# Two residual blocks on one core: the token-mixing inputs split by halves, the first delta head loaded under the gate's projection, and six mixing buffers

## The chip, the cores and the metric

The kernel runs on 1 core of one Trainium2 chip. The metric is the device time of one execution in microseconds (us).

## The reference

Two residual blocks follow each other on `x` of 1024 tokens by 1024 channels, all float32.

The first block normalises `x` (RMS norm) and projects it to eight groups of 512 channels and sixteen gate columns. Four groups go to a neighbourhood attention with 8 heads on a 16 by 64 grid. The other four (dq, dk, dv, dz) go to a gated delta rule with 4 heads of 128 channels, run forwards and backwards in chunks:

```
qkv = silu(conv5(concat(dq, dk, dv)))             # q, k l2-normalised per head
a_mat = strict_lower((kb k^T) * decay) + I        # one matrix per chunk, head, direction
u, w = triangular_solve(a_mat, [v*beta, kb*exp(g)])
for each chunk:                                   # the recursion, state S is 128 x 128
    v_new = u - w S
    o     = (q*exp(g)) S + intra v_new
    S     = S*exp(g_last) + (k*exp(g_last - g))^T v_new
o = rmsnorm(o_forward + o_backward) * dn_norm_w * silu(dz)
y = concat(attn * silu(az), o) @ w_out ;  x = x + y
```

The second block (stick-breaking attention with 8 heads, chunkwise retention with 4 heads, two gated branches, an output projection) takes the result.

## The kernel before

**One order written ahead.** `schedule()` is a planner: small generators (streams) put items such as `("g", b, t, k)` (one of 8 contraction steps of tile `t` of block `b` of a projection) into one list, `plan.items`, by modelled costs (`work`) and modelled engine clocks. Each engine then walks this one list and emits its own part of each item, with semaphore waits. So an instruction that waits on TensorE (PE), ScalarE (ACT), VectorE (DVE), GpSimd (POOL) or in SyncE's queue of transfers (SP) holds back all that stands behind it in the list on that engine. A stream has a rank; those of a lower rank are served first.

**Stage x.** The blocks `dn0` to `dn3` (dq, dk, dv), `na0` to `na3` (attention) and `dz` (the delta gate, `X_LAST`) are projections of `x`. A product in float32 is made of three matmuls on a high and a low part: `HH`, `HL` for the tokens (128 x 8 x 1024: contraction step, then token), `WH` for the weights (10 or 11 slots of 1024 columns). The weights come from HBM into one of 8 buffers `RAW` and are split by ACT and DVE (item `w`). `dz` is made of eight tiles of 128 tokens; the last pair of attention heads (`na3`) is worked off between its matmuls. ACT moves each tile to `TM[:, 2]`; after tiles 3 and 7 the item `zs` takes the silu of half of it on ACT (L2228, with a table load before and one after), scales it on POOL (L2933) and stores it to `dz_d`.

**The delta inputs.** Earlier, q, k, v after the convolution were stored to `dnc_d`, the matrices of the chunks to `lt_d`, the inverses of their 32 x 32 diagonal blocks to `vi_d`, `xb_d`, `xe_d`, and the intra-chunk scores to `at_d`. The space of `HH`, `HL` and `WH` is needed for them, so they come back when the stage is over. Per head `h`, by SP: `dl` (q and k, v, and `LT`: 0.5 + 0.5 + 0.5 + 1 MB at L1684 to L1686, the first two of them in one transfer), `dv` (the inverse, 1 MB, with `XB` and `XE`, L1698 to L1701), `dt` (1 MB, L1712). All wait for `x_read()`, the last matmul of `dz`. Head 0 uses `H0` (the space of `HH`), head 1 `H1` (that of `HL`), heads 2 and 3 `TM[:, 0]` and `TM[:, 1]`, with `TM[:, 2]` and a part of `WK` for their inverses. Head 2's `dv` and `dt` also wait for `c_zst`, the end of both stores of the gate.

**Per head on the engines.** `d2`: 4 groups of transposes (L1747) that turn v and k. `e0` to `e3`: the levels that join the diagonal inverses to the full 128 x 128 inverse, first 32 x 32 products (L1950 to L1963), then 64 x 64 ones (L1969, L1976), each followed by a copy on ACT or DVE, in two banks of PSUM. On PE every `d2` and every level waits for `c_dl` (the head's q, k and v). Then the recursion in 8 steps, both directions side by side: `r0` (L1992, L1995, then DVE), `r1` (L2011, then ACT), `r2` (L2018, L2023, then DVE). `f1` and `f2` (L2380 and L2751 to L2770) norm and gate the head's output. Streams: `pre` (d2) and `levels` have rank 1 for heads 0 and 1 and rank 2 for heads 2 and 3, `recursion`, `gate` and `finish` rank 0.

**Mixing.** `st mxd h` transposes head h's output for the projection by `w_out`; `ld mix t` (L1723, L1724) loads 128 tokens of the attention's output and its gate into one of 3 buffers, `mz` multiplies them on POOL (L2972), `st mix t` transposes them. `mix_turn` starts when both `f1(0)` and `f1(1)` are planned. Then `wo0`, the first half of the projection by `w_out`, begins. Its weights are items `w` 72 to 79; the first three are split during the recursion, the rest after it.

Of the kernel before, what the change touches and what calls it, by code (L numbers as in the profile page):

```python
# [293 lines left out]
def work(item):  # L294
# [41 lines left out]
    if kind == "rm":  # L336
# [74 lines left out]
def schedule():  # L411
# [373 lines left out]

    plan.spawn(solve())
    for name in X:
# [6 lines left out]
        if name == "dz":  # L794
            plan.drain(has("da", 1))
            plan.spawn(gate_side())
        if name == "na1":
            plan.drain(has("co", 3, 2))
# [72 lines left out]
    def finish(h):  # L871
# [5 lines left out]
        yield has("r2", 1, 7)  # L877
# [6 lines left out]
    def mix_in():  # L884
# [3 lines left out]
        for n in range(8):  # L888
            if n == 3:
# [5 lines left out]
    def mix_turn():  # L895
        for h in range(2):
            yield has("f1", h)
        free_banks()
        plan.spawn(mix_load())
        for t in range(8):  # L900
# [3 lines left out]
            st("mix", t, (0,))  # L904
            yield

    def mix_load():
        plan.both(*(("ld", "mix", n) for n in range(3)))
        for t in range(5):
            yield has("st", "mix", t, 0)  # L910
            put("ld", "mix", t + 3)

    plan.spawn(share())
    for h in range(4):
# [4 lines left out]
        plan.spawn(finish(h))  # L919
    plan.spawn(mix_turn(), 3)  # L920
# [216 lines left out]
def build(nc, x, x_t, norm_w, w_in, gq, gk, rpb, conv_w, a_log, dt_bias, dn_w, w_out,  # L1137
# [4 lines left out]
    with ctx:  # L1142
# [27 lines left out]
        RAW = sb("RAW", [128, NRAW, 512])  # L1170
        TM = sb("TM", [128, 3, 4096])
# [4 lines left out]
        HHa = lent.enter_context(nc.sbuf_tensor("HH", [128, 8, 1024], F32R))  # L1176
        HLa = lent.enter_context(nc.sbuf_tensor("HL", [128, 8, 1024], F32R))
# [9 lines left out]
        def hh_hl(stage):  # L1187
            return (HHa, HLa) if stage == "x" else (HHb, HLb)

# [73 lines left out]
        SUB0, SUB1 = WHF[:, 3072:6144], WHF[:, 9216:11264]  # L1263
        DA = [H0[:, 0:4096], H1[:, 0:4096], TM[:, 0, :], TM[:, 1, :]]
        DB = [H0[:, 4096:8192], H1[:, 4096:8192], TM[:, 2, :], NAB]
# [22 lines left out]
        LT = [WHB[:, 0:2, :], WHB[:, 6:8, :], WHB[:, 2:9:6, :], LT3.rearrange("p (d c) -> p d c", d=2)]  # L1288
# [16 lines left out]
        ring_a, ring_z = ([SUB0[:, i * 512:(i + 1) * 512] for i in range(o, o + 3)] for o in (0, 3))  # L1305
# [173 lines left out]
        c_nz, c_ma = ([semaphore(f"{n}{i}") for i in range(m)] for n, m in (("c_nz", 2), ("c_ma", 3)))  # L1479
# [38 lines left out]
        def x_read():  # L1518

            b = X_LAST  # L1520
            return at["g", b, tiles_of(b)[-1], 7, "done"]

# [45 lines left out]
        def _(e):  # L1568
# [28 lines left out]
            for item in plan.items:  # L1597
# [73 lines left out]
                elif kind == "dl":  # L1671
                    h = a[0]
                    n, c0 = h // 2, h % 2 * 8
                    w.wait_ge(*x_read())
                    for cc, v in conv_stored(h):
                        w.wait_ge(cc, v)
                    w.wait_ge(c_pl, 64 * (n + 1))
                    if h >= 2:
                        w.wait_ge(c_mix[h - 2], 512)
                        w.wait_ge(c_nz[h - 2], 32)  # L1680
# [5 lines left out]
                    e.dma_start(LT[h], lt_d[n][:, :, c0:c0 + 8, :].rearrange("p d c k -> p d (c k)")).then_inc(c_vx[h], 16)  # L1686
                elif kind == "dv":
                    h = a[0]
                    n, c0 = h // 2, h % 2 * 8
                    w.wait_ge(*x_read())  # L1690
# [7 lines left out]
                    e.dma_start(DB[h][:, 0:2048].rearrange("p (d c) -> p d c", d=2),  # L1698
                                vi_d[n][:, :, c0:c0 + 8, :].rearrange("p d c k -> p d (c k)")).then_inc(c_vx[h], 16)
# [1471 lines left out]
```

## Time and profile before

| | |
|---|---|
| median of 3 runs | 2238.9 us (2236.53 to 2239.04) |
| the profiled execution | 2240.78 us, span 2238.9 us |
| PE busy | 2155.8 us (96%) |
| DVE, ACT, POOL busy | 1086.3, 943.1, 386.1 us |
| granted TensorE clock over the span | 0.981 of full speed |

The span goes from the first to the last instruction. The profile gives for each engine what it did and, where it sat idle, what released it; the granted clock is the share of full speed that TensorE was given. PE's share is that of its modelled busy time, an average over stages with different limits.

### The profile page before, as it was taken

What the parts mean: (1) busy time and instruction counts of PE and PEld (TensorE: products, weight loads), DVE (VectorE), ACT (ScalarE), POOL (GpSimd) and SP (SyncE); (2) the same over time, 40 slices, a digit from 0 to 9 for tenths busy, and PEclk for the clock granted to TensorE, in tenths of its full rate; (3) what the DMA queues carried; (4) which work ended last, traced back from release to release, by engine and by line L of the source; (5) the groups of instructions that cost most, each with busy time, mean ns of one, the idle gap of its engine ahead of it and who ended that gap; (6) DMA issues with size and microseconds to landing.
All of it is one profiled execution on the core that took longest, in us unless ns stands there. A gap on an engine that the chain in (4) does not pass through costs nothing.

```text
span 2238.9 us, 29041 instructions
## 1 busy us (share of the span) xinstructions
PE 2155.8 (96%) x11559; PEld 1775.5 (79%) x11559; DVE 1086.3 (49%) x2025; ACT 943.1 (42%) x1712; POOL 386.1 (17%) x594
## 2 busy tenths in 40 slices
PE   7999999997887999999999999999999999999998
PEld 5787777776886888887888788887888878888887
DVE  5776444431366334667456755546425242433441
ACT  4655454553463234655455645643132313232220
POOL 5011452563013010000000000005202020110011
PEclk9999999999797999999999999999999999999999
DMA  4455454433724221122111111012221212344222
GB/s 146 134 191 180 115 147 127 109 98 119 310 70 165 72 86 38 39 71 62 48 34 57 57 57 39 29 33 71 85 71 34 62 34 88 101 157 140 94 93 86
DMA packets 169672, 209.76 MB, mean 94 GB/s; under 512 B 36320, under 2 KB 122816, under 8 KB 168000
## 3 DMA queue, kind: packets, MB, share of 16 engines
q1 hardware_dynamic: 148848, 140.71, 20.3%
q0 software_dynamic: 20688, 67.19, 9.4%
q8 instruction: 91, 1.49, 0.3%
q14 instruction: 45, 0.37, 0.1%
HBM read 150.41 MB, written 53.77 MB: 91 GB/s over the span
## 4 chain that ended last, share of the span: by engine, by line
PE 90%; DVE 3%; ACT 2%; DMA 2%; issue 2%; POOL 1%; SPq 1%; DVEq 0%; POOLq 0%; ACTq 0%
PE PS L1787 14%; PE PS L1789 13%; PE PS L1788 13%; PE PS L1781 9%; PE PS L1783 9%; PE PS L1782 9%; PE PS L1747 5%; PE PS L2073 3%; PE PS L2052 3%; PE PS L1882 2%; PE PS L2105 1%; PE PS L2118 1%; DMA WHF<-xe_d 1%; PE PS L1859 1%; DVE WH L2502 1%
## 5 line engine op out<-in xcount | busy, mean ns | idle before, releaser
L1787 PE MATMUL PS<-WH,HH 128*128 128x512 f32 x1344 | 549.5, 409 | 5.1 <-DVE WK L2557 5.1
L1789 PE MATMUL PS<-WH,HL 128*128 128x512 f32 x1344 | 527.3, 392 | 0.0
L1788 PE MATMUL PS<-WH,HH 128*128 128x512 f32 x1344 | 526.5, 392 | 0.0
L1781 PE MATMUL PS<-HH,WH 128*128 128x512 f32 (+1 forms) x976 | 399.1, 409 | 15.5 <-DVE WH L2502 12.1
L1783 PE MATMUL PS<-HH,WH 128*128 128x512 f32 (+1 forms) x976 | 383.1, 393 | 0.0
L1782 PE MATMUL PS<-HL,WH 128*128 128x512 f32 (+1 forms) x976 | 382.5, 392 | 0.0
L1787 PEld LDWEIGHTS PS<-WH,HH 128*128 128x128 f32 x1344 | 254.2, 189 | 61.4 <-issue 8.0
L1789 PEld LDWEIGHTS PS<-WH,HL 128*128 128x128 f32 x1344 | 253.8, 189 | 55.7
L1788 PEld LDWEIGHTS PS<-WH,HH 128*128 128x128 f32 x1344 | 254.9, 190 | 44.5
L2502 DVE SCALAR_TENSOR_TENSOR WH<-RAW,WK,WH 128x512 fp32r<-128x512 f32 (+2 forms) x248 | 183.5, 769 | 198.6 <-ACT WH L2127 198.2
L1781 PEld LDWEIGHTS PS<-HH,WH 128*128 128x128 f32 (+1 forms) x976 | 183.4, 188 | 54.2 <-DVE WH L2502 13.3
L2127 ACT ACTIVATE TM<-PS 128x512 f32<-128x512 f32 (+3 forms) x229 | 122.1, 545 | 238.4 <-PE PS L1789 148.7
L1783 PEld LDWEIGHTS PS<-HH,WH 128*128 128x128 f32 (+1 forms) x976 | 182.9, 187 | 41.4
L1782 PEld LDWEIGHTS PS<-HL,WH 128*128 128x128 f32 (+1 forms) x976 | 183.5, 188 | 35.9
L2127 ACT ACTIVATE WH<-RAW,WK 128x512 fp32r<-128x512 f32 (+2 forms) x248 | 167.3, 704 | 71.1 <-PE PS L1783 52.7
L2887 POOL DMA_DIRECT2D sig_d<-WK x32 | 17.6, 550 | 535.9 <-DVE WK L2573 535.9
L2555 DVE TENSOR_TENSOR WK<-TM 128x256 f32<-128x256 f32 x64 | 27.2, 425 | 167.6 <-ACT TM L2127 167.0
L1747 PE MATMUL PS<-WK,TM 128*128 128x128 f32 x584 | 87.8, 278 | 12.1 <-DVE TM L2836 6.2
L1747 PEld LDWEIGHTS PS<-WK,TM 128*128 128x128 f32 x584 | 71.8, 143 | 30.4 <-DVE TM L2836 7.2
L2127 ACT ACTIVATE WK<-PS,WK 128x512 f32<-128x512 f32 (+2 forms) x94 | 50.7, 565 | 100.6 <-PE PS L1747 98.5
L2814 DVE TENSOR_TENSOR_SCAN WK<-WK 128x639 f32<-128x639 f32 (+4 forms) x64 | 86.2, 1347 | 0.2
L2127 ACT ACTIVATE HH<-PS 128x512 fp32r<-128x512 f32 x64 | 35.5, 596 | 101.8 <-PE PS L1747 101.7
(316 smaller groups left out, 2895.5 us busy)
## 6 DMA issues: line engine op xcount, KB each, us to landing
RAW<-in_w_in SPq DMA_DIRECT2D x200, 256.0 KB, 3.2
RAW<-in_w_out SPq DMA_DIRECT2D x32, 256.0 KB, 3.6
sig_d<-WK POOLq DMA_DIRECT2D x32, 256.0 KB, 2.5
WK<-sig_d POOLq DMA_DIRECT2D x32, 256.0 KB, 3.2
WK<-in_rpb POOLq DMA_DIRECT2D x16, 480.0 KB, 4.7
RAW<-in_w_in SPq DMA_DIRECT2D x32, 192.0 KB, 5.3
dnc_d<-TM SPq DMA_DIRECT2D x12, 512.0 KB, 4.0
TM<-dnc_d SPq DMA_DIRECT2D x10, 512.0 KB, 4.8
```

The lines of the kernel that those rows point to most:

```text
L1747: return e.transpose(o, i, ident[b:b + p, b:b + p] if p < 128 else ident)
L1781: e.matmul(ps, wh, hh, start=k == 0, stop=False)
L1782: e.matmul(ps, wh, hl, start=False, stop=False)
L1783: mm = e.matmul(ps, wl, hh, start=False, stop=k == 7)
L1787: e.matmul(ps, hh, wt[:, 0:width], start=k == 0, stop=False)
L1788: e.matmul(ps, hh, wt[:, 512:512 + width], start=False, stop=False)
L1789: mm = e.matmul(ps, hl, wt[:, 0:width], start=False, stop=k == 7)
L2052: mm = e.matmul(PS[:, z0 + c:z0 + c + n], chunk(L["q"], i), L["k"][:, c:c + n], start=True, stop=not last)
L2073: mm = e.matmul(bank(tb, 128), turned(h)[:, j, :], tokens(sb_buf(h))[:, j, 256:384], start=j == 0, stop=j == i)
L2127: return e.activation(o, i, ACT.Copy) if scale is None else e.activation(o, i, ACT.Copy, scale=scale)
L2502: stt(out=hl[:, 512:512 + width], in0=r, scalar=g, in1=hi, op0=ALU.mult, op1=ALU.subtract).then_inc(*w.sig(*item, "lo"))
L2814: e.tensor_tensor_scan(P, one.to_broadcast([128, (i + 1) * 128 - 1]), P, 0.0, ALU.mult, ALU.add).then_inc(*w.step())
```

## The change

The inputs of stage x lie by halves of the tokens, `[128, 2, 8, 512]`, so that the first 512 tokens of `HH` and of `HL` are free when the fourth of the eight tiles of `dz` has been made (`half_read`). Head 0 now takes these two halves, head 1 the other two. Head 0's five groups of loads are asked for after that tile and not after the last; head 2's q, k and v as soon as the attention's heads of its buffer are stored. `LT` moves from `dl` to `dv`, which goes first, and the levels on PE wait for `dv` alone. `pre` and `levels` still begin after the last matmul of `dz`. The mixing has six buffers, two of them in `EXT`, a new one, and in `LT3`; `mix_load` and `mix_gate` are streams of their own that begin when the last levels are done; the transposes `st mix` come after `st mxd 0`. Two more weight tiles of `wo0` are split ahead of the end of the recursion. The planner's costs of the three loads are new.

```diff
-        "dl": [("bus", 7500), ("dma", 2000)],
-        "dv": [("bus", 4000), ("dma", 2000)],
-        "dt": [("bus", 3000), ("dma", 2000)],
+        "dl": [("bus", 4000), ("dma", 2000)],
+        "dv": [("bus", 6200), ("dma", 2000)],
+        "dt": [("bus", 2600), ("dma", 2000)],
...
+    def share_half():
+        yield has("g", X_LAST, 3, 7)
+        for kind in ("dv", "dl", "dt"):
+            plan.aside(kind, 0)
+            yield
+    def share_pair():
+        yield has("nw", 2)
+        yield has("nx", 2)
+        plan.aside("dl", 2)
...
     def share():
         yield has("g", X_LAST, 7, 7)
-        plan.both(*((kind, h) for h in range(2) for kind in ("dl", "dv")), ("dt", 0), ("dt", 1))
+        plan.both(("dv", 1), ("dl", 1), ("dt", 1))
         yield has("zs", 1)
-        plan.both(("dl", 2), ("dv", 2), ("dt", 2))
+        plan.both(("dv", 2), ("dt", 2))
         yield has("nw", 3)
-        plan.both(("dl", 3), ("dv", 3), ("dt", 3))
+        plan.both(("dv", 3), ("dl", 3), ("dt", 3))
     def pre(h):
+        yield has("g", X_LAST, 7, 7)
         yield has("dl", h)
...
     def levels(h):
-        yield has("dl", h)
+        yield has("g", X_LAST, 7, 7)
         yield has("dv", h)
...
     def gate(h):
...
-        if h >= 2:
-            yield has("f2", h - 2)
+        yield has("f2", h - 2) if h >= 2 else has("dt", 3)
...
     def finish(h):
...
-        yield has("r2", 1, 7)
+        yield has("f1", 1)
         free_banks()
...
     def mix_in():
...
-            if n == 3:
+            if n == 5:
                 yield has("r2", 2, 7)
                 yield has("r2", 3, 7)
...
     def mix_turn():
+        yield has("f1", 1)
+        free_banks()
+        yield has("st", "mxd", 0, 1)
+        for t in range(8):
+            yield has("mz", t)
+            st("mix", t, (0,))
+            yield
+
+    def mix_load():
+        yield has("e3", 3, 1)
+        yield has("dt", 3)
+        plan.both(*(("ld", "mix", n) for n in range(3)))
         for h in range(2):
-            yield has("f1", h)
-        free_banks()
-        plan.spawn(mix_load())
+            yield has("r2", h, 7)
+        plan.both(*(("ld", "mix", n) for n in range(3, 6)))
+        for t in range(2):
+            yield has("st", "mix", t, 0)
+            put("ld", "mix", t + 6)
+
+    def mix_gate():
         for t in range(8):
             yield has("ld", "mix", t)
             put("mz", t)
             yield
...
-        HHa = lent.enter_context(nc.sbuf_tensor("HH", [128, 8, 1024], F32R))
-        HLa = lent.enter_context(nc.sbuf_tensor("HL", [128, 8, 1024], F32R))
+        HHa = lent.enter_context(nc.sbuf_tensor("HH", [128, 2, 8, 512], F32R))
+        HLa = lent.enter_context(nc.sbuf_tensor("HL", [128, 2, 8, 512], F32R))
...
-        DA = [H0[:, 0:4096], H1[:, 0:4096], TM[:, 0, :], TM[:, 1, :]]
-        DB = [H0[:, 4096:8192], H1[:, 4096:8192], TM[:, 2, :], NAB]
+        DA = [H0[:, 0:4096], H0[:, 4096:8192], TM[:, 0, :], TM[:, 1, :]]
+        DB = [H1[:, 0:4096], H1[:, 4096:8192], TM[:, 2, :], NAB]
...
-                    w.wait_ge(c_dl[h], 32)
                     if kind == "d2":
+                        w.wait_ge(c_dl[h], 32)
```

## Rows read from the trace of the kernel before

**Rows 1.** The page, part 2: PE's busy tenths in 40 slices of 56 us.

```profile
PE   7999999997887999999999999999999999999998
```

**Rows 2.** Waits of PE from 540 to 600 us, then from 590 to 711.7 us: total, times, longest.

```profile
PE PS L1950 <- DMA WHF<-xe_d: 8.2, 2, 4.6
PE PS L1747 <- DMA H<-dnc_d: 6.9, 1, 6.9
...
PE PS L1747 <- DVE WK L2770: 6.4, 1, 6.4
PE PS L1992 <- DVE TM L2747: 3.7, 1, 3.7
```

**Rows 3.** Stretches: us, busy (x instructions) of PE, PEld, DVE, ACT, POOL, PEclk, DMA share, GB/s.

```profile
558.80:572.50 13.70, 13.19 (x236) 11.70 (x236) 3.75 (x7) 4.03 (x9) 1.79 (x2) 0.50 1.01 390
...
578.00:587.00 9.00, 8.62 (x149) 8.00 (x150) 2.10 (x5) 4.62 (x12) 0.00 (x0) 0.59 1.01 401
587.00:651.00 64.00, 60.77 (x880) 58.38 (x881) 37.32 (x105) 38.57 (x117) 4.36 (x6) 1.00 0.36 136
694.50:711.60 17.10, 7.38 (x33) 6.26 (x33) 13.84 (x19) 6.87 (x13) 6.41 (x5) 0.60 0.20 64
```

**Rows 4.** Timeline of PE: start us, us, what, idle before it in brackets.

```profile
543.93 0.39 PE L1789 MATMUL PS<-WH,HL 128*128 128x512 f32 x1
551.23 2.98 PE L1747 MATMUL PS<-WK,H 128*128 128x128 f32 x12 [6.91 <-DMA H<-dnc_d]
558.84 0.23 PE L1950 MATMUL PS<-RAW,WHF 32*32 32x32 f32 x1 [4.63 <-DMA WHF<-xe_d]
...
571.41 1.11 PE L1747 MATMUL PS<-WK,H 128*128 128x128 f32 x4
576.09 0.23 PE L1950 MATMUL PS<-RAW,WHF 32*32 32x32 f32 x1 [3.57 <-DMA WHF<-xe_d]
...
578.92 1.06 PE L2011 MATMUL PS<-H 128*128 128x128 f32 x4
...
672.36 1.20 PE L1992 MATMUL PS<-WHF,TM 128*128 128x128 f32 x4 [3.72 <-DVE TM L2747]
...
677.54 0.61 PE L2011 MATMUL PS<-WHF,TM 128*128 128x128 f32 x4
...
711.61 0.78 PE L1787 MATMUL PS<-WH,HH 128*128 128x512 f32 x1
```

**Rows 5.** Pieces of the chain of work: start us, us, what.

```profile
628.59 1.83 PE PS L1976 x32
...
632.84 0.45 PE PS L2011 x4
```

**Rows 6.** Timeline of ACT: the gate's tiles 3 and 7, the silu, the first level.

```profile
514.47 0.67 ACT L2127 ACTIVATE TM<-PS,WK 128x512 f32<-128x512 f32 x1
...
544.36 0.69 ACT L2127 ACTIVATE TM<-PS,WK 128x512 f32<-128x512 f32 x1 [4.75 <-PE PS L1789]
...
548.28 1.28 ACT L2229 ACT_TABLE_LOAD   x1
...
559.94 1.54 ACT L2127 ACTIVATE WHF<-PS 32x256 f32<-32x256 f32 x4 [5.09 <-PE PS L1951]
```

**Rows 7.** Timeline of POOL, its transfers included.

```profile
469.77 8.13 POOL L2887 DMA_DIRECT2D mix_d<-TM  x16 [0.35 <-POOL TM L3005]
...
553.34 0.82 POOL L2887 DMA_DIRECT2D dz_d<-TM  x1 [0.50 <-POOL TM L2933]
565.71 1.88 POOL L2887 DMA_DIRECT2D WK<-dz_d  x2 [11.54 <-DMA dz_d<-TM]
...
709.46 1.27 POOL L2972 TENSOR_TENSOR WHF<-WHF 128x512 f32<-128x512 f32 x1 [10.70 <-DMA WHF<-z_d]
```

**Rows 8.** Timeline of SP's queue: the instruction that issues each transfer.

```profile
544.35 0.33 SPq L1684 DMA_DIRECT2D H<-dnc_d  x1
...
587.58 2.25 SPq L1712 DMA_DIRECT2D WK<-at_d  x1
```

More of the change, by code:

```diff
@@ L903, in mix_turn @@
             yield
[L904 to L911, printed above, removed]
     plan.spawn(share())
@@ L919, in schedule @@
         plan.spawn(finish(h))
+    plan.spawn(mix_load(), 3)
+    plan.spawn(mix_gate(), 3)
     plan.spawn(mix_turn(), 3)
@@ L1304, in build @@
         area = Area(base)
-        ring_a, ring_z = ([SUB0[:, i * 512:(i + 1) * 512] for i in range(o, o + 3)] for o in (0, 3))
+        ring_az = [(m[:, i * 512:(i + 1) * 512], m[:, j * 512:(j + 1) * 512])
+                   for m, i, j in ((EXT, 0, 1), (LT3, 0, 1), (LT3, 2, 3), (SUB0, 0, 3), (SUB0, 1, 4), (SUB0, 2, 5))]
         h2 = [area.take(1024) for _ in range(3)]
@@ L1478, in build @@
         c_vg = [semaphore(f"c_vg{g}") for g in range(4)]
-        c_nz, c_ma = ([semaphore(f"{n}{i}") for i in range(m)] for n, m in (("c_nz", 2), ("c_ma", 3)))
+        c_nz, c_ma = ([semaphore(f"{n}{i}") for i in range(m)] for n, m in (("c_nz", 2), ("c_ma", 6)))
         c_zero, c_pk, c_pg, c_pl, c_pa, c_mt, c_im = (
@@ L1521, in x_read, with half_read @@
             return at["g", b, tiles_of(b)[-1], 7, "done"]
+        def half_read():
+            return at["g", X_LAST, 3, 7, "done"]
         def na_read():
@@ L1717, in _ @@
                         for h in range(2):
[L1718 removed]
+                            if 3 <= n < 6:
+                                w.wait_ge(*at["r2", h, 7, "oc"])
                             w.wait_ge(c_mix[h], 512)
                             w.wait_ge(c_nz[h], 32)
[L1721 to L1725 removed]
+                        if 1 <= n < 3:
+                            w.wait_ge(*at["e2", 3, 1, "q"])
+                        if n >= 6:
+                            w.wait_ge(*at["st", "mix", n - 6, 0, "t"])
+                        mix, z = ring_az[n % 6]
+                        e.dma_start(mix, mix_d[n * 128:(n + 1) * 128, 0:512]).then_inc(c_ma[n % 6], 16)
+                        e.dma_start(z.rearrange("p (g k) -> p g k", g=4),
+                                    z_d[:, n * 128:(n + 1) * 128, :].rearrange("g p k -> p g k")).then_inc(c_ma[n % 6], 16)
                         continue
@@ L1785, in _ @@
                         ps = bank(m, width)
-                        hh, hl = HH[:, k, t * 128:(t + 1) * 128], HL[:, k, t * 128:(t + 1) * 128]
+                        hh, hl = (tokens_of(m, stage_of(b), k, t * 128, 128) for m in (HH, HL))
                         e.matmul(ps, hh, wt[:, 0:width], start=k == 0, stop=False)
@@ L2162, in _ @@
                     w.wait_ge(c_x[k], 16)
-                    copy(HHa[:, k, :], xin(k)).then_inc(*w.sig(*item, "hi"))
+                    copy(HHa[:, :, k, :], by_half(xin(k))).then_inc(*w.sig(*item, "hi"))
                 elif kind == "xq":
@@ L2176, in _ @@
                     if stage == "mix":
-                        for h in range(2):
-                            w.wait_ge(*at["f1", h, "ss"])
+                        w.wait_ge(*at["st", "mxd", 0, 1, "t"])
                     if stage == "mxd":
+                        w.wait_ge(*at["f1", 1, "ss"])
                         copy(HHb[:, 4 + t, half * 512:(half + 1) * 512], bank(place[item][0])).then_inc(*w.sig(*item, "hi"))
@@ L2970, in _ @@
                     t = a[0]
-                    w.wait_ge(c_ma[t % 3], 32 * (t // 3 + 1))
-                    e.tensor_tensor(ring_a[t % 3], ring_a[t % 3], ring_z[t % 3], ALU.mult).then_inc(*w.sig(*item, "o"))
+                    mix, z = ring_az[t % 6]
+                    w.wait_ge(c_ma[t % 6], 32 * (t // 6 + 1))
+                    e.tensor_tensor(mix, mix, z, ALU.mult).then_inc(*w.sig(*item, "o"))
                 elif kind == "dg":
```

44 lines of the change are left out of this document (23 added, 21 removed).

## The prediction

> **What bounds the kernel now.** I read the busy tenths first. TensorE (PE) is at nine tenths in nearly every slice of 56 us; behind the start, the slices that fall short are three in a row, the eleventh to the thirteenth, 560 to 728 us [rows 1]. So the kernel is bound by PE, and the change, which removes no product, can only win where PE stands idle or runs at the low clock. The waits of PE name the places [rows 2], and its timeline puts them in order [rows 4].
>
> The gate's projection ends at 544.3 us. PE then waits 6.9 us for the first loads of a delta head, 4.6 us for head 0's inverse and 3.6 us for head 1's (8.2 us the two together), 15.1 us in all [rows 2, 4]. Head 0's recursion begins at 578.9 us, 34.6 us behind the projection, and the output projection `wo0` at 711.6 us [rows 4]. That stretch is 711.6 - 544.3 = 167.3 us long.
>
> What work is in it, at the full clock? A group of one product for both directions takes 0.45 us [rows 5]. The recursion has 8 steps of four heads: `r1` and the output half of `r2` 32 times each, the state half 28 times, `r0` two groups 28 times, together 148 groups or 66.6 us. Transposes (16 groups of `d2`, 8 of `mxd`, 8 of `mix`, by the same 0.45) make 14.4 us. A head's levels: from 558.8 to 572.5 us PE was busy 13.19 us at a granted clock of 0.50, three transposes of about 1.1 us among it, which leaves 9.9 us, or 5 at the full clock; the 64 x 64 products alone show 1.83 us per level at the full clock [rows 3, 4, 5]. Four heads: 20 us. Sum 101 us. So 66 us of the 167 are lost, and they lie at both ends: in the middle (587 to 651 us) PE is busy 60.8 of 64 us at clock 1.00, while the clock is 0.50 from 558.8 to 572.5, 0.59 until 587, and in 694.5 to 711.6 us PE is busy 7.4 of 17.1 us at 0.60 [rows 3].
>
> **The change part by part.**
>
> *Head 0's loads under the gate's projection.* They are 1.5 + 2 + 0.3 + 1 = 4.8 MB. The rate with all DMA engines busy is 390 to 401 GB/s [rows 3], so 12 to 13 us. The fourth tile of the gate is moved by ScalarE (ACT) at 514.5 us [rows 6], which bounds its matmuls; the loads then land by some 532 us, 12 us ahead of the end of the projection. SP's queue issues nothing between 487 and 544 us but waits for this projection, so a wait for its half holds nothing back [rows 8]. The matmuls under it read what has been split already. Cost nothing, if these 12 us of cover hold; without them each us late comes back as a wait. Head 2's q, k, v (1.5 MB, 4 us) wait for a store that began at 469.8 us and took 8 us to issue [rows 7], so they go out about 488 us. Cost nothing.
>
> *Levels wait for the inverse alone, `LT` with it.* Head 1's `dv` is now 2.4 MB and first in the queue after 544.35 us: 6.2 us at 390 GB/s, with a latency bounded by the first wait (1.5 MB landed in 6.9 us, so 2.9 over 4.0), lands near 553.5 us instead of 576 [rows 3, 4, 8]. That is beside head 0's levels. Costs nothing.
>
> *What is late next.* All 15 us of waiting do not turn into work. At 544.4 us ACT moves the last gate tile, loads a table, takes the silu and loads a table again; it is free at 549.6 us [rows 6]. The first level's copy is ACT's and is behind that in the planned order, for `gate_side` has rank 0 and the levels rank 1. So head 0's `e0` products and a transpose or two run at once, and then PE waits about 4 us. Such a gap has a price: after the 3.7 us of waiting that end at 672.4 us a group of four matmuls spreads over 1.20 us, and over 0.61 at 677.5 us, when the clock is back [rows 4]. The Trainium skill, "TensorE: Matmul & The Clock Gate", What's actually happening, tells the same against this change: idle time takes the array from 2.4 to 1.2 GHz, so a change that only shortens a gap can keep its slow clock. The trace agrees with it, with 0.50 granted behind the waits [rows 3].
>
> From the first copy to the end of the last level head 0 took 571.4 - 559.9 = 11.5 us, all at the low clock [rows 4, 6]; with the 5 us of products at the full clock it would be 6.5. So the levels end between 549.6 + 6.5 = 556.1 and 561.1 us, and a clock that stays up would make the forecast 2209 instead of 2214. I take the slow side, 561, less 1 for transposes that are already done. Head 0's recursion begins at about 560 us instead of 578.9: **19 us**, bounds 15 and 23.
>
> *The clock behind it.* In the kernel before, the clock was low for 8 us more, at 0.59 for 9 us of nearly full work [rows 3]; at the full clock these 8.6 us are 5. Head 1's inverse and all its inputs are there from the start now, PE has no third wait, and the clock should be back within head 1's levels. I take 2 us, bounds 0 and 4.
>
> *The end.* The last two heads' last steps are where the tail is lost: two recursions don't fill PE, and norms, copies and the mixing run between them on ACT and DVE (the 3.7 us wait above is for DVE). Before, head 3's loads were planned to end 4 x (7.5 + 4 + 3) = 58 us behind the projection, now, by the new costs of what is left, 34.4, which is 24 us sooner. Head 0's recursion is planned some 12 us sooner, as only its 7.5 + 4 us of loads fall away. So head 3 is ordered 12 us nearer to head 0. Loads permit it: 1.5 MB of head 2 and 4.8 of head 0 are gone from the 19.3 MB, the other 13 MB end near 544.3 + 2.9 + 33 = 580, or 584 with the gate's store at 553.3 us [rows 7], against beyond 590 before, where the last issue took from 587.6 to 589.8 us [rows 8]. A step pair moved out of the tail costs PE the same 4.5 us but saves the idle time around it: between the wait at 672.4 and the start of `wo0` 39 us hold 10 us of the last step pairs, 17 us for norm, gate, transposes of head 3. For one or two of them I count 2 to 3 us each, so 4.
>
> *Six mixing buffers.* The last product of the mixing waited till 709.5 us for its load, 10.7 us on POOL [rows 7]; it then held `wo0` until 711.6. But head 3's own gate ended so late, too: PE's 6.4 us wait is for DVE L2770 [rows 2], after which the transposes and their copies take 3 us. So the mixing alone brings 0 to 1 us; with its copies and those of two more weight tiles earlier, ACT and DVE are freer at the end, at most 3. I take 1 us. That mixing copies stand among steps of heads 2 and 3 is the price, and it is already in the 4 above.
>
> *Nothing.* The layout by halves: each matmul still reads 128 or 512 elements in a row; the split of `x` writes two runs of 512 for one of 1024, for which no row shows a price. Bounds: nothing, or 0.2 us each on eight splits, 1.6. I take 0.
>
> **Sum.** 19 + 2 + 4 + 1 = 26 us. What follows `wo0` is PE at nine tenths to the end [rows 1] and shifts as a whole. Against the profiled execution of 2240.8 us, that is 2214.8; the median lies 1.9 below that execution, so I forecast **2214 us**. Bounds of the terms: 15 + 0 + 0 + 0 - 1.6 = 13 gives 2227; 23 + 4 + 9 + 3 = 39 gives 2201.
>
> **The rivals.** *A, forecast*, chance 0.60, its own range 2206 to 2224.
>
> *B, the loads of heads 2 and 3 set the pace.* Head 2's inverse waits on SP for the gate's second store, 1 MB issued at 553.3 us, and what waited for it on POOL went on at 565.7 [rows 7]. So it can't be issued before about 561 and lands 9 us later, at 570 to 575, while the planner, which models no such wait, expects it at about 565. If its first level stands in PE's order ahead of steps of heads 0 and 1, they stand too, with a second drop of the clock. Wait 6 to 10 us and half of some 10 us of work: 12 us of the 26 go, 2226. For it: the order is fixed and the store is not modelled. Against it: PE's groups take longer than planned (`r1` is planned at 0.23 us and takes 0.45 [rows 5]), so it comes late to every place. Chance 0.17.
>
> *C, the tail goes as well.* All recursions run side by side and the mixing is out of the way. Up to 587 us PE did about 15 us of work (busy time by its clock [rows 3]) in 42.7, 28 lost; in the middle 3 are lost, so of the 66 some 35 lie behind 651 us. If a third of that goes, 12 instead of 5, the gain is 33 us, 2206 by the profiled run and the median; with half of it, 2200. For it: 17 us with 7.4 busy [rows 3]. Against: it is a chain of one head, which nothing of the change shortens. Chance 0.12.
>
> *D, slower.* One mechanism: head 2's first level is put ahead of the greater part of head 0's recursion and finds its load late. PE stands from about 560 until 575 at worst, 15 us; the clock is low for some 9 us of work more, as it was before, 4.5 us; the shorter tail (4 us) and the clock's term (2 us) go; and the levels of head 3, in the same two banks, come 5 us late. That is 30 us against 26 won, 2243, up to 2248 with the terms' own bounds. It decides from the point at which fewer than two steps of head 0 are ordered before that level. Chance 0.06.
>
> *E, no change*: the loads were not the true limit, and the order after 587 us (95% busy) takes as long wherever it begins. The rows speak against it, since a fixed order shifts with its start. Chance 0.05, half of it within 0.2%, the rest a gain of under 10 us.
>
> **How the numbers follow.** A measurement of this kernel tells 0.2%, 4.5 us. Faster: A, B, C and half of E, with a part of D's milder cases, 0.91. Same 0.04, slower 0.05. The range takes in the ends of A to C: 2200 to 2230 us; outside remain D, most of E and a larger tail gain, 0.2 at most.
>
> **What would show it.** In the profile of the changed kernel: loads of `H` and `WHF` issued near 515 us and landed by 535; no wait of PE for `dnc_d` behind the gate's projection, but one of about 4 us for ACT; r1 of head 0 (L2011's counterpart) at 560; granted clock above 0.8 by 570; the last loads landed by 585; the first matmul of `wo0` near 686; no POOL wait for `z_d`. The prediction is wrong if PE waits for `xe_d` again at head 2 (B, D), if the silu does not stand in the way (more gain), or if the recursions of heads 2 and 3 lie as far behind as before.

## The result, and the profile after

The changed kernel takes 2227.2 us, median of 5 runs (2223.5 to 2232.7), the kernel before 2239.0 (2236.5 to 2242.8). The ratio is 0.9958, with a 95% interval of 0.9941 to 0.9974: faster by 0.4%, between 6 and 13 us. The forecast was 2214 us, 25 us less than before. The direction is right and the time lies in the range, but less than half of the forecast gain came.

The profiled execution took 2223.5 us, the fastest of the five. The page, part 2, PE's busy tenths. Slices ten to thirteen were 7, 8, 8, 7 before [rows 1] and are 8, 9, 9, 7 now:

```profile
PE   7999999998997999999999999999999999999998
```

The two in the middle are full now, the outer two still are not. The gate's projection ends at 539.2 us, 5 us earlier than before; that is a spread between executions (537.7 to 545.7 us in the profiles of all kernels below but one, and 541.1 in a second profile of the kernel before), so every time below is counted from this end where it matters. Waits of PE from 539.4 to 590 us, then from 590 to 695.2 us, as [rows 2]:

```profile
PE PS L1993 <- DMA WHF<-xe_d: 3.2, 1, 3.2
PE PS L1790 <- ACT RAW L2170: 2.8, 1, 2.8
PE PS L2004 <- issue: 1.6, 1, 1.6
...
PE PS L1790 <- DVE H L2813: 7.4, 1, 7.4
PE PS L1790 <- DVE WK L2813: 7.2, 1, 7.2
```

The 15.1 us of waiting for loads came down to 3.2, and 2.8 us for ACT were added. The timeline of PE, as [rows 4]:

```profile
551.40 0.23 PE L1993 MATMUL PS<-RAW,WHF 32*32 32x32 f32 x1 [3.22 <-DMA WHF<-xe_d]
...
675.88 1.97 PE L1790 MATMUL PS<-WK,H 128*128 128x128 f32 x8 [7.37 <-DVE H L2813]
...
682.62 0.71 PE L2066 MATMUL PS<-WHF,WK 128*128 128x128 f32 x4
...
695.19 0.78 PE L1830 MATMUL PS<-WH,HH 128*128 128x512 f32 x1
```

From the end of the gate's projection to `wo0` it is 156.0 us, against 167.5 before: 11.5 us less, which is the measured gain (11.9 us by the medians). L1993 is `e0` of head 1, and the load it waits for is head 1's, issued only behind the projection. Three stretches show what the 11.5 us are made of: to the first `r1`, on to the last product of a recursion (L2066 above), and on to `wo0` (L1830). PE's busy time is the time in which it has a product under way; a low clock makes it longer, a wait does not count in it. Columns: us, PE busy (x instructions), granted clock, DMA share, GB/s. The kernel before, then the changed one:

```profile
544.20:579.00 34.80, 19.04 (x318) 0.60 0.99 360
579.00:693.90 114.90, 100.41 (x1266) 0.94 0.41 143
693.90:711.70 17.80, 8.08 (x37) 0.61 0.22 72
sum 167.50, PE 127.53; mean PE 42.51
```

```profile
539.20:571.10 31.90, 25.02 (x458) 0.61 0.84 293
571.10:682.60 111.50, 96.25 (x1129) 0.94 0.38 127
682.60:695.20 12.60, 5.33 (x33) 0.79 0.54 191
sum 156.00, PE 126.59; mean PE 42.20
```

PE's busy time is almost the same, 127.5 and 126.6 us. Its idle time fell from 40.0 to 29.4 us: 15.8 to 6.9 ahead of the first `r1`, 14.5 to 15.3 in the middle, 9.7 to 7.3 at the end. So the gain is idle time, 8.9 us of it from the front; what the clock gave is in the busy time, and that is under 1 us. Granted clock in the short stretches behind the projection, as [rows 3]; the columns are the same:

```profile
545.00:548.00 3.00, 0.93 (x4) 0.74 0.99 322
548.00:551.00 3.00, 0.18 (x1) 0.50 1.04 395
...
554.00:557.00 3.00, 3.00 (x31) 0.50 0.99 407
...
569.00:572.00 3.00, 3.00 (x21) 0.50 1.00 334
572.00:575.00 3.00, 3.00 (x37) 0.71 1.04 413
```

PE is busy from 554 us on, and its clock still has the low level of its two, 1.2 GHz, until 572 us and in a part of the row after it: 18 us or a little more.

### The profile page after: what moved, and what is told of

It is laid out like the page before. It is cut to its first block, busy times and chain, and to the rows that moved or that the text cites. A ratio compares the mean times of both kernels' runs of the same rounds, so it can differ in the third digit from the quotient of the medians.

```text
span 2221.7 us, 29033 instructions
## 1 busy us (share of the span) xinstructions
PE 2150.2 (97%) x11559; PEld 1770.5 (80%) x11559; DVE 1085.9 (49%) x2025; ACT 942.7 (42%) x1712; POOL 386.3 (17%) x594
## 4 chain that ended last, share of the span: by engine, by line
PE 91%; DVE 4%; ACT 2%; DMA 1%; issue 1%; POOL 1%; SPq 0%; DVEq 0%; POOLq 0%; ACTq 0%
PE PS L1830 14%; PE PS L1832 13%; PE PS L1831 13%; PE PS L1824 9%; PE PS L1826 9%; PE PS L1825 9%; PE PS L1790 5%; PE PS L2116 3%; PE PS L2095 3%; PE PS L1925 2%; PE PS L2148 1%; PE PS L2161 1%; PE PS L1902 1%; DVE WH L2545 1%; PE PS L2135 1%
## 5 line engine op out<-in xcount | busy, mean ns | idle before, releaser
L1830 PE MATMUL PS<-WH,HH 128*128 128x512 f32 x1344 | 548.2, 408 | 5.2 <-DVE WK L2600 5.2
L1830 PEld LDWEIGHTS PS<-WH,HH 128*128 128x128 f32 x1344 | 254.0, 189 | 61.4 <-issue 8.0
L2598 DVE TENSOR_TENSOR WK<-TM 128x256 f32<-128x256 f32 x64 | 27.3, 426 | 167.5 <-ACT TM L2170 166.9
L2116 PEld LDWEIGHTS PS<-TM 128*128 128x128 f32 x576 | 73.0, 191 | 6.6 <-issue 2.2
```

What stands on the lines that cost most here:

```text
L1830: e.matmul(ps, hh, wt[:, 0:width], start=k == 0, stop=False)
L2116: mm = e.matmul(bank(tb, 128), turned(h)[:, j, :], tokens(sb_buf(h))[:, j, 256:384], start=j == 0, stop=j == i)
```

## The experiments

In each paragraph "stretch" is the time from the end of the gate's projection to `wo0`, "first `r1`" and "last product" are counted from that end too, and idle is PE's in the stretch. One profiled execution gives them: the kernel before gave 167.5 and 168.1 us in two, the changed kernel 156.0 and 158.0, so I read nothing into 2 us. Products that belong to no result count as busy time.

**Both kernels once more.** Label `again`, nothing edited: 

> The changed kernel once more, on the chip of the next three. Its ratio to the kernel before should be 0.996 again, and the stretch from the end of the gate's projection to the first matmul of wo0 155.8 us against 167.3. If the 5 us that the profiled execution was shorter ahead of that stretch come again, they belong to the change; the theory is that they are the spread of executions.

2226.3 us (2223.9 to 2229.4), ratio 0.9951 [0.9934, 0.9969]; stretch 158.0, idle 27.9, busy 130.1. Label `before_again`, nothing edited: 

> The kernel before once more, for a second profiled execution. If the 4.9 us by which the changed kernel's profile had ended the gate's projection earlier are spread between executions: the gate's projection ends anywhere in 538 to 546 us, and from its end to the first product behind the delta rule 166 to 169 us (167.5 in the first). If that stretch itself spreads by more than 2 us, the 11.5 us by which the changed kernel's is shorter are less sure by as much.

2238.2 us, one run. The projection ends at 541.1 us, first `r1` +34.6, last product +150.6, stretch 168.1, idle 40.3 (15.7, 14.7, 9.9 in the three parts).

**The loads' planned place back behind the projection.** Label `late_loads`:

```diff
-            plan.spawn(share_pair())
-            plan.spawn(share_half())
...
-        plan.both(("dv", 1), ("dl", 1), ("dt", 1))
+        plan.both(*((kind, h) for h in range(2) for kind in ("dv", "dl")), ("dt", 0), ("dt", 1))
```

> The changed kernel with head 0's loads and head 2's q, k, v asked for behind the gate's projection again; mixing, halves and order of dv and dl stay. Theory split (the early loads won 6 us up to the last step of the recursion, the mixing 5 behind it): the stretch is 161 to 163 us, so 5 to 7 us slower than the changed kernel, and still faster than before. Rival front (the early loads won all of it, as the prediction had it, 25 of 26): the stretch is 166 to 168 us, no faster than before. Rival planner (by the planned times alone, 164.8 against 152.1): 12 us slower.

2227.9 us, 0.9956 [0.994, 0.9973]: no difference. The run did not do what it was to do. SP's wait is `half_read()` whatever the planned time is, and nothing was ahead of it in the queue:

```profile
512.93 0.59 SPq L1734 DMA_DIRECT2D H<-vi_d  x1
```

So only planned times moved, and they are worth nothing here.

**The same, with the wait moved as well.** Label `x_late`: as `late_loads`, and

```diff
-                    w.wait_ge(*(x_read() if h else half_read()))
+                    w.wait_ge(*x_read())
```

at the three places. 

> late_loads once more, with head 0's loads behind the end of the gate's projection in fact: in late_loads and dl_first SP still issued them at 513 and 508 us, since only their place among the planned times had moved and their own wait was for half of the projection. Theory early loads (head 0's early loads let its first levels run 6 us sooner): the last product of the recursion comes at 147 to 149 us instead of 143.4, the stretch is 160 to 162 us, ratio about 0.998. Rival mixing alone (all of the gain is behind the recursion, since the low clock and the second heads' loads set the pace): last product 143 to 146, stretch 156 to 158, ratio 0.995.

2237.8 us, 0.9999 [0.9988, 1.001]: the whole gain is gone, though the six buffers stayed. Waits of PE from 538 to 605 us:

```profile
PE PS L1991 <- DMA WHF<-xe_d: 10.7, 1, 10.7
PE PS L1788 <- DMA H<-dnc_d: 3.0, 1, 3.0
```

Stretch 168.6, idle 36.7, of it 15.2 ahead of the first `r1` against 5.5 in `late_loads`. That is 9.7 us of idle time for 9.9 us of median: with the new mixing in place, issuing head 0's loads early is worth 10 us.

**The kernel before's load order, costs and waits.** Label `dl_first`: `late_loads`, and

```diff
-        "dl": [("bus", 4000), ("dma", 2000)],
-        "dv": [("bus", 6200), ("dma", 2000)],
+        "dl": [("bus", 7500), ("dma", 2000)],
+        "dv": [("bus", 4000), ("dma", 2000)],
...
     def levels(h):
-        yield has("g", X_LAST, 7, 7)
+        yield has("dl", h)
```

with `LT` loaded in `dl` and the levels waiting for `c_dl` again. 

> The mixing and the halves of the changed kernel with the delta loads of the kernel before: dl with LT first, behind the projection, every level waiting for dl, the old planned costs. With late_loads it splits what is ahead of the tail: late_loads had its last recursion product 143.2 us behind the gate's projection, the kernel before 149.7. Theory inverse first (the 6 us come from levels that wait for the inverse alone, early or late loads): last product at 149 us, wo0 at 161 to 162, ratio about 0.998. Rival (all of the gain is the mixing, the 6 us are the spread of executions): last product at 143 to 145, wo0 as in the changed kernel, ratio 0.995.

2229.4 us, 0.9956 [0.9943, 0.997]. Head 0's loads still went out at 508 us, under the projection, so this tells the order of the loads, the levels' waits and the planned costs alone: they are worth nothing. But the order of the products changed, and that makes this run the plainest on the prediction's main term. The first `r1` comes at +21.6 us, 10 earlier than in the changed kernel:

```profile
541.00:562.60 21.60, 17.55 (x318) 0.60 0.96 358
562.60:687.10 124.50, 107.01 (x1290) 0.93 0.43 149
687.10:697.90 10.80, 2.61 (x12) 0.58 0.47 169
```

Busy time is 127.2 us and idle time 29.7, against 126.6 and 29.4 in the changed kernel, and the stretch is 156.9 against 156.0. Label `base_mix` is the same with `x_read()` at the three places, so that against the kernel before only the mixing and the layout by halves are new. 

> dl_first once more with head 0's loads behind the end of the projection in fact: the loads and the waits of the kernel before in every point, with the mixing (six buffers, loaded ahead, transposes after head 0's) of the changed one. Theory early loads: like the kernel before up to the recursion's last product (149 to 150 us behind the projection), then 5 us less to wo0, 162 us, ratio 0.998. Rival mixing alone: 156 to 158 us, ratio 0.995.

2242.0 us, 1.001 [1.0, 1.002], stretch 171.6, idle 37.2. The new mixing alone brings nothing. Its idle time is even 3 us less than in the kernel before; but the granted clock from the first `r1` to the last product is 0.88 instead of 0.94, and PE is busy 134.4 us instead of 127.5.

**Three mixing buffers, each loaded when its turn comes.** Label `three_bufs`:

```diff
-    plan.spawn(mix_load(), 3)
-    plan.spawn(mix_gate(), 3)
...
-                        mix, z = ring_az[n % 6]
+                        if n >= 3:
+                            w.wait_ge(*at["st", "mix", n - 3, 0, "t"])
+                        mix, z = ring_az[n % 3]
```

with `mix_load` spawned in `mix_turn`, as before the change. It is not the mixing of the kernel before in every point: the turn still comes behind `st mxd 0`, and two more weight tiles are still split early. 

> The changed kernel with the mixing in three buffers that are loaded when its turn comes, the early loads kept. Theory split: from the last product of head 3's recursion to wo0 it takes 17 us again and not 12.6, stretch 160 to 161 us, 4 to 5 us slower than the changed kernel. Rival front: no more than 1 us slower. Rival planner: 9 us slower (160.9 against 152.1).

2239.9 us, 1.0009 [0.9997, 1.0021]: again the whole gain is gone, now with the early loads in place. First `r1` +31.3 and last product +145.4 are those of the changed kernel; behind them the end is 22.7 us instead of 12.6. PE's timeline there:

```profile
695.18 1.94 PE L1777 MATMUL PS<-WK 128*128 128x128 f32 x8 [7.87 <-DVE WK L2800]
701.54 1.09 PE L1777 MATMUL PS<-WK,WHF 128*128 128x128 f32 x4 [3.57 <-POOL WHF L3003]
705.37 1.09 PE L1777 MATMUL PS<-WK,WHF 128*128 128x128 f32 x4 [2.74 <-POOL WHF L3003]
706.88 1.09 PE L1777 MATMUL PS<-WK,WHF 128*128 128x128 f32 x4 [0.42 <-POOL WHF L3003]
707.61 0.78 PE L1817 MATMUL PS<-WH,HH 128*128 128x512 f32 x1
```

and POOL's:

```profile
700.14 1.26 POOL L3003 TENSOR_TENSOR WHF<-WHF 128x512 f32<-128x512 f32 x1 [10.06 <-DMA WHF<-z_d]
```

The last three mixing tiles have become the end of the chain. Without the new buffers the time won in front is given back there. Only one mixing tile was left behind head 3's transposes in the kernel before (the 1.1 us wait for POOL at 710.88 us in its timeline), so a part of the 22.7 us can come from the later turn and not from the three buffers.

**No silu in the way.** Label `no_silu`; it leaves out the silu of the second half of the gate:

```diff
-                    e.activation(z, z, ACT.Silu).then_inc(*w.sig(*item, "z"))
-                    e.preload_act_table_set(LN_EXP)
+                    if half:
+                        copy(z, z).then_inc(*w.sig(*item, "z"))
+                    else:
+                        e.activation(z, z, ACT.Silu).then_inc(*w.sig(*item, "z"))
+                        e.preload_act_table_set(LN_EXP)
```

> The changed kernel without the silu of the second half of the gate: a plain copy and no table loads in its place, all orders the same, so 4.5 us of 544 to 549 us (540 to 546.6 in the changed one) become 1.9. Theory silu (ACT's silu ahead of head 0's second level holds PE and lets the clock fall): PE's 2.8 us wait goes, and with it the low clock, so the stretch falls by 8 us or more. Theory load (head 1's first level stands in PE's list ahead of head 0's third, and its load lands 12 us behind the projection): PE waits for xe_d longer by what it no longer waits for ACT, the clock stays low until about 573 us, and the stretch falls by 0 to 2 us.

2228.0 us, 0.9957 [0.9942, 0.9972]: nothing. ACT's timeline of the changed kernel says why its order was other than I had put it:

```profile
540.49 1.62 ACT L2170 ACTIVATE WHF<-PS 32x256 f32<-32x256 f32 x4 [0.38 <-PE PS L1994]
542.12 1.28 ACT L2271 ACT_TABLE_LOAD   x1
543.42 1.91 ACT L2271 ACTIVATE TM<-TM 128x2048 f32<-128x2048 f32 x1
545.35 1.28 ACT L2272 ACT_TABLE_LOAD   x1
546.64 0.78 ACT L2170 ACTIVATE RAW<-PS 32x256 f32<-32x256 f32 x2
```

The copies of `e0` come first, those of `e1` behind the silu; and what PE does next is head 1's `e0`, whose load lands 12 us behind the projection anyway. In `no_silu` PE's wait for ACT is gone, and the one for that load is 5.7 us, where the changed kernel had 2.8 and 3.2.

**Head 1's levels behind head 0's.** Label `head_order`, in `pre` and in `levels`:

```diff
         yield has("g", X_LAST, 7, 7)
+        if h == 1:
+            yield has("e3", 0, 1)
```

> The changed kernel with head 1's transposes and levels behind head 0's last level in every engine's list. Theory order (head 1's first level, whose load lands 12 us behind the projection, holds head 0's third level): the 3.2 us wait for xe_d goes, head 0's recursion begins some 6 to 10 us sooner than at 31.9 us, and the stretch falls by 3 us or more. Theory clock (what is saved in waits is lost at the low clock, for small products don't raise it, and PE's work for both heads is the same): head 0's recursion begins sooner, the clock is 0.50 until about 30 us or longer all the same, and the stretch changes by less than 2 us. The planner expects 1 us slower (153.0 against 152.1).

The first `r1` comes at +19.1 us, near what the prediction had. Yet 2237.9 us, 0.9996 [0.9984, 1.0008]. Waits of PE from 538 to 605 us:

```profile
PE PS L1997 <- DMA WHF<-xe_d: 9.3, 1, 9.3
PE PS L1794 <- ACT RAW L2174: 2.8, 1, 2.8
```

That load is head 2's inverse, which stands behind the gate's second store in SP's queue: rival B's mechanism. The last product comes at +148.8, stretch 166.1, idle 33.9, busy 132.2. Of the 10 us more than in the changed kernel some 4.5 are idle time and 5.6 busy time; the granted clock from the first `r1` to the last product is 0.85.

**Head 0's levels under the projection.** Label `overlap`: head 0's `d2` and levels are spawned with the gate's projection, `pre(0)` and `levels(0)` no longer behind it.

```diff
+            plan.spawn(levels_early(), 1)
+            plan.spawn(pre_early(), 1)
```

> The changed kernel with head 0's transposes and levels let in among the second half of the gate's projection, where its loads have landed and PE's clock is full; they share that projection's two banks. Theory clock: head 0's 5 us of levels and 2 us of transposes cost 7 us there instead of some 13 at the low clock and their waits, so end of the projection 7 us later and wo0 some 12 to 14 us less behind it: 6 us faster than the changed kernel. Theory silu and load (nothing can be done with PE until head 1's load has landed at 12 us, whatever is ready): the recursion of head 0 waits for the silu, wo0 falls by 5 to 8 us behind the projection, and the time is the same as the changed kernel's. The planner expects wo0 at 147.4 instead of 152.1 us behind it.

2245.4 us, 1.0033 [1.0018, 1.0048]. The stretch is 148.5, the shortest of all, for PE has less to do in it (busy 120.0). But the projection ends at 569.2 us, 30 us later: what it saved behind is paid more than once in front.

**Identity products in the waits.** They belong to no result, go to a free bank, and keep PE at work. Label `warm_all`, 24 and 30 in the two waits of the front and 4 ahead of each level of heads 0 and 1:

```diff
+                    n_fill = FILL.get((kind, *a), EACH if kind != "d2" and h < 2 else 0)
+                    if n_fill:
+                        for done in na_read():
+                            w.wait_ge(*done)
+                        for _ in range(n_fill):
+                            e.matmul(bank(3, 128), ident, ident, start=True, stop=True)
```

> The changed kernel with idle work on PE, products of the identity by itself into a bank that nobody reads: 24 and 30 of them (2.7 and 3.3 us at the full clock) where PE waits for the silu and for head 1's load, and 4 (0.45 us) ahead of each of the 16 level groups of heads 0 and 1, 7 us. Theory clock (waits and small products keep the clock at 0.50 from 8 to 34 us behind the projection, and that costs 11 us): the granted clock of that stretch is 0.9 or more, PE's own work there takes 11 us instead of 22, against 7 us of idle work, so the stretch falls by 2 to 5 us. Rival (the clock isn't what holds it, but loads and copies): the clock rises and the stretch grows by 3 to 7 us. If the clock stays at 0.50 it grows by 14 us, and the cause of the low clock is another.

2234.9 us, 0.9976 [0.9967, 0.9986]. One such product took 0.22 us, twice what I had put, so the 118 of them are 26 us. Two stretches:

```profile
540.00:572.00 32.00, 31.63 (x485) 1.00 0.83 281
572.00:665.00 93.00, 91.47 (x1240) 1.00 0.33 119
```

The clock is at its high level in both. Busy is 144.3 us: without the 26 it is 118, against 126.6 in the changed kernel. So the low clock costs the products 8 us (12 by the second profile of the changed kernel, which is busy 130.1). Label `warm_gap` has transposes instead, 24 and 28, in the two waits alone; they took 0.11 us each:

```diff
+FILL, EACH = {('d2', 0, 'k', 0): 24, ('e0', 1, 0): 28}, 0
...
+                            tr(bank(3, 128), ident)
```

> warm_all showed the clock at 1.00 all through, at the price of 118 products of the identity that took 0.22 us each, twice what was written (26 us). Here idle work only where PE waits: 24 and 28 transposes of the identity (0.11 us each, 2.7 and 3.1 us), none between the level groups. Theory clock as a matter of waits (the clock falls in the two waits and stays low because small products don't raise it, but wouldn't fall by them): granted clock 1.00 in the 34 us behind the projection, the stretch falls by the 11 us that the low clock costs, to 145 to 147. Theory clock as a matter of the products (32 x 32 and 64 x 64 products alone let it fall): it falls to 0.50 within head 0's and head 1's levels, and the stretch is 152 to 156.

2224.9 us (2222.7 to 2227.4), 0.9939 [0.9923, 0.9954]; stretch 152.9, busy 124.2 with 5.7 of transposes, so 118.5 again. The clock did what the first reading had said, the stretch what the second had said: of those 8 us only 3 reach the end, for the next wait opens:

```profile
569.00:572.00 3.00, 1.01 (x16) 1.00 1.00 342
572.00:575.00 3.00, 0.00 (x0) 0.74 1.07 376
575.00:578.00 3.00, 2.40 (x67) 0.50 0.98 400
```

5.6 us for head 2's inverse. Label `warm_two` is the same with 2 transposes ahead of each level of heads 0 and 1 (`EACH` 2). 

> warm_gap with two transposes of the identity (0.22 us) ahead of each of the 16 level groups of heads 0 and 1, 3.6 us in all. If the waits alone make the low clock, 3 to 4 us slower than warm_gap; if the small products do, faster than warm_gap, by up to 7 us, stretch 147 to 150.

2224.0 us, 0.9934 [0.9918, 0.995]; stretch 156.6. These two are the fastest versions run, 1 to 3 us below the changed kernel by their medians; the intervals overlap with its own.

Label `warm_three` fills the third wait too:

```diff
-FILL, EACH = {('d2', 0, 'k', 0): 24, ('e0', 1, 0): 28}, 0
+FILL, EACH = {('d2', 0, 'k', 0): 24, ('e0', 1, 0): 28, ('e0', 2, 0): 44}, 0
```

> The changed kernel with identity transposes that go to nobody in three of TensorE's waits behind the gate's projection: 24 and 28 in the two waits of warm_gap, and 44 more (at 0.11 us each in warm_gap, 4.8 us) in the wait of 5.6 us for the inverse of heads 2 and 3. If the waits alone take the clock down: granted clock 1.00 from the gate's end through 600 us (warm_gap had 0.59 in 572 to 580), the levels of head 2 some 1 to 2 us shorter, from the gate's end to the first product behind the delta rule 149 to 152 us (152.9 in warm_gap), and a time within 3 us of warm_gap's 2224.9, so 2220 to 2225. If small products bring the clock down by themselves: again 0.5 to 0.66 somewhere in 550 to 600, and no gain on warm_gap. If the transposes themselves delay the levels: stretch 156 or more, 2227 or more.

2230.2 us (11 runs), 0.9975 [0.9964, 0.9986]. This refutes what I held until then, that the waits alone take the clock down:

```profile
551.00:554.00 3.00, 2.88 (x40) 1.00 1.01 416
554.00:557.00 3.00, 2.02 (x101) 1.00 0.81 322
557.00:560.00 3.00, 2.65 (x29) 0.72 0.19 30
560.00:563.00 3.00, 3.00 (x24) 0.50 0.90 255
...
581.00:584.00 3.00, 2.88 (x36) 0.70 1.02 416
```

From 545 to 570 us PE has no wait above 0.6 us, and the clock falls all the same at 558 us. The 44 transposes run from 570.0 to 575.0 us, no wait for `xe_d` is left, and at 582 us the clock falls once more, behind an idle 2.3 us for which the profile names no releaser. In `warm_gap` the instructions are the same up to there, 3.4 us later by the clock of the profile (its projection ends at 541.1 us, against 537.7), and its clock stays at 1.00 with PE no busier:

```profile
557.00:560.00 3.00, 2.25 (x96) 1.00 0.89 363
560.00:563.00 3.00, 2.15 (x53) 1.00 0.17 36
```

Label `warm_order` puts the two ideas together, the order of `head_order` and a filled front:

```diff
+FILL, EACH = {('d2', 0, 'k', 0): 24, ('e0', 2, 0): 70}, 0
```

> The order of head_order (head 1's levels only behind head 0's last level) with 24 transposes in the wait for SV's copies and 70 (7.7 us) in the wait for the inverse of heads 2 and 3, which was 9.3 us in head_order. If head_order lost (stretch 166.1 us, 2237.9) because of its long wait and the low clock of 572 to 600 behind it: the clock stays at 1.00, the stretch comes to 154 to 158 and the time to 2226 to 2231. If it lost by the order itself (head 1's recursion starts late, its 8 chunks end later): stretch 162 or more, 2234 or more, at a clock of 1.00.

2237.9 us, 1.0003 [0.9993, 1.0013]. The first `r1` is at +15.1 us, earlier than the prediction asked for, the clock is 1.00 until then and the 15.1 us hold 1.0 us of idle time:

```profile
540.80:555.90 15.10, 14.06 (x281) 1.00 0.93 317
555.90:688.30 132.40, 114.08 (x1387) 0.90 0.42 142
688.30:705.60 17.30, 9.49 (x45) 0.61 0.44 158
sum 164.80, PE 137.64; mean PE 45.88
```

And the last product comes at +147.5, 2 us earlier than before the change. The clock did not hold behind it:

```profile
572.00:597.00 25.00, 21.83 (x352) 0.52 0.75 289
```

So neither of the two outcomes named ahead was met, and this run alone can't tell the order from the low clock that follows. (The busy sum has 94 transposes in it, 10 us at 0.11.)

## Why the prediction was half right

**What held.** The early loads went out at 506 us, no `dnc_d` wait was left behind the projection, and the wait for ACT came (2.8 us for the forecast 4). No product waits for POOL ahead of `wo0` any more (POOL itself still waits for `z_d`). That the time lies in the stated range owes more to the width of the range than to its terms. The DMA engines fall idle at 589 us, 50 behind the projection, where I had asked for 41; the loads of heads 2 and 3 go out behind the gate's second store, from 560 to 573 us.

**The step that failed is the 19 us**, "head 0's recursion begins at about 560 us instead of 578.9". It failed twice.

First, the date. The first `r1` came 31.9 us behind the projection, not 16. I had head 0's levels run through; in the fixed order of PE head 1's first level stands ahead of head 0's third, and its load lands at +12 us (3.2 us of wait). And the low clock held from +7 us to +34.

Second, and this is the greater error, the date is not worth what I paid for it. `dl_first` reached +21.6 us, 10 earlier than the changed kernel, with the same busy and the same idle time, and its stretch is 156.9 us against 156.0: these 10 us brought nothing. `warm_order` reached +15.1 us and `head_order` +19.1, and their stretches are 164.8 and 166.1 us, 9 and 10 longer, a part of it by the low clock behind. A recursion that starts earlier only changes which products PE does first. Before the first `r1` the kernel before did 318 instructions, the changed one 458: the levels of head 1 simply stand on the other side of it. What counts is PE's idle time, and its busy time at the clock it gets. The front had 15.8 us of idle time, of which 8.9 went; that is what stood behind the forecast's 19. More was never there to be had except by the clock.

**The clock, 2 us.** It brought nothing: 0.61 ahead of the first `r1` against 0.60, 0.94 in the middle both times, and busy 126.6 against 127.5 us. I expected it back "within head 1's levels", at 570 us, 26 behind the projection's end; it was back 34 us behind it, and at 0.66 again in 580 to 585. The low clock costs 8 us of products or more here by two runs (118 and 118.5 us busy without the fill). The Trainium skill, "TensorE: Matmul & The Clock Gate", What's actually happening, was cited against this change, and of the waits the trace agrees: 0.50 is granted right behind them. The Trainium skill, "TensorE: Matmul & The Clock Gate", A second HAM failure mode: psum-queue depth-cycling, describes a kernel that idles briefly between groups of products so often that its clock goes back and forth. `warm_three`, which falls to 0.50 without a wait above 0.6 us, looks like that; no run here separates it from another cause.

**The work at full clock, 101 us.** With the front at the high level it is 118. In `warm_all` 8.6 us of that still run at about 0.5 in the tail (682 to 692 and 699 to 706 us), so at full clock it would be some 114. Of the 167 us the lost part was thus not 66 but 49 to 53, 40 of it idle, and the prediction's upper cases drew on 13 to 17 us that did not exist. Which term of the 101 is short is open.

**Slips in the working.** The short slices of [rows 1] are four, the tenth to the thirteenth (504 to 728 us), and the tenth holds the first of the waits. The sum is 1 us off: 2240.8 less 26 less 1.9 is 2213, and the bounds come to 2226 and 2200 in the same way. Neither changes the argument.

**The end, 4 us, and the mixing, 1 us.** By the trace they gave 2.4 us of idle time behind the last product, less 0.8 in the middle. But 1 us as the price of the mixing buffers was the wrong question: given the early loads, three buffers instead of six cost 12 us by the stretches (156.0 to 168.1), and without the early loads the new mixing gives nothing (`x_late` and `base_mix`, 168.6 and 171.6 us of stretch). With early loads and three buffers the mixing is the new end of the chain; with the new mixing and late loads the front's idle time stays in `x_late` (15.2 us), and in `base_mix` (11.6 us) the low clock takes what the idle time gives. The kernel before with the early loads and nothing else was not run, and `three_bufs` keeps the later turn of the mixing; so that the early loads alone are worth nothing is likely, not shown.

**The rivals.** B's 2226 us meets the measured 2227.2 by luck, for its wait does not show in the changed kernel. But B named the right place: head 2's inverse behind the gate's second store is the next wait, 9.3 us in `head_order`, 5.6 in `warm_gap`. In the changed kernel head 1's levels cover it, and a prediction that takes the wait for `dnc_d` away must put this one in. C is out: 7.4 and 7.2 us of waiting for DVE are still in the tail. Both are for the norm and gate of a head ahead of its transposes, so by the trace that chain, and not the mixing, sets the end.

**The silu** "in the way" was an argument from ACT's planned order; `no_silu` shows it costs nothing.

**What stays open.** Why the clock fell in `warm_three` at 558 us and not in `warm_gap`. How much of the 9 us that `warm_order` is longer is its order and how much its low clock from 572 to 597 us. And head 2's inverse with a way past the gate's second store was not tried; by the runs it would pay only together with a clock that holds.

## What to carry to other kernels

Price an earlier start by the idle time that it removes from the bounding engine, never by the distance that its first instruction moves: split the stretch into busy and idle; what is not idle can be won only by less work or a higher clock, and an order that lowers the clock loses there. When two parts of a change sit at two ends of one chain, price each with and without the other; here the new mixing without the early loads gave nothing, nor did the early loads with three buffers. And when a wait goes, name the next one in the queue with its landing time before adding up.

## What the runs showed of the hardware

Identity transposes in a wait kept the granted clock at 1.00 for 31 us in which it was 0.61 without them, and cost 0.11 us each (128 x 128, f32); the same as a plain product took 0.22. With plain products it stayed at 1.00 for 125 us (`warm_all`); of the four kernels with transposes one lost it 21 us behind the projection's end (`warm_three`), the others some 32 us behind it. The low level can last long behind a wait: in the changed kernel PE was busy from 552 us on, and got 0.50 until 572.
